# Routing from rows that are not yet normalised, in a decoder layer with experts

### What is the reference?

```python
x = x + hybrid_mixer(...)                  # ends with merged @ w_out; this sum is called x2 below
h = rms_norm(x, ffn_norm_g)
p_grp = softmax(h @ w_coarse + b_coarse)   # 4 groups
p_top, grp = top_k(p_grp, 1)
fine = (h @ w_fine + b_fine).reshape(-1, 4, 8)
fine_sel = fine[grp]                       # the 8 experts of the chosen group
top_logit, local = top_k(fine_sel, 2)
w = softmax(top_logit) * p_top
# per expert: y += combine[:, e] * ((silu(gate) * up) @ w_exp_out[e]),
#   gate, up = split(h @ w_exp_in[e], 2)
x = x + y
```

### What was edited?

The residual sum is written to h2, already in the order in which it is turned, and not back to xs. `turn` takes this unscaled x2, and the reciprocal root of the mean square is applied to the logits together with the bias, in one VectorE operation, so that the bias is no longer a matmul and is now loaded into all 128 rows. ScalarE scales h2 in place afterwards, and the gather waits for that. TensorE's order changes: the first tile's turn stands in the middle of the third part of the projection, its logits ahead of the fourth part, and the first half of the second tile is turned in the middle of the fourth part. Since the projection's sum stays in PSUM, `open_result` adds x to it instead of writing x2. VectorE writes ranks and places before it reads the counts. The path for an overloaded expert (`Else`) is adapted; it does not run with these inputs.

```diff
         w_router = sb("w_router", [P, KD, G + E])
-        b_router = sb("b_router", [1, G + E])
+        b_router = sb("b_router", [P, G + E])
         before = sb("before", [P, P])
...
         s_root2 = sem("root2_ready")
+        s_rstd2 = sem("x2_scales_ready")
         s_h2 = sem("h2_ready")
+        s_x2_back = sem("x2_taken_back")
         s_h2T_ps = sem("h2T_in_psum")
...
+        logits = at(16.25, TT * NL).rearrange("p (a n) -> p a n", a=TT)
+
         def router_ps(a):
...
             return bank(5 + 2 * a)[:, 0:E]
-        count_ps = bank(5)[:, 2 * E:3 * E]
+        count_ps = bank(7)[:, 2 * E:3 * E]
...
             nc.scalar.activation(av, unit(8).rearrange("p (a w) -> p a w", a=TT), ACT.Copy).then_inc(s_free[0], 1)
-            act.dma_start(b_router[0:1, 0:G], b_coarse[0:1, :]).then_inc(s_router_w, 16)
-            act.dma_start(b_router[0:1, G:G + E], b_fine[0:1, :]).then_inc(s_router_w, 16)
+            act.dma_start(b_router[:, 0:G], b_coarse[0:1, :].broadcast_to([P, G])).then_inc(s_router_w, 16)
+            act.dma_start(b_router[:, G:G + E], b_fine[0:1, :].broadcast_to([P, E])).then_inc(s_router_w, 16)
             for half in range(2):
...
                     act.wait_ge(s_x2, 2 * a + half + 1)
-                    nc.scalar.activation(at(14.5 + a + half / 2, W), xs[:, a, half * W:(half + 1) * W], ACT.Square,
+                    nc.scalar.activation(at(14.5 + a + half / 2, W), h2[:, a, half * W:(half + 1) * W], ACT.Square,
                                          accum_out=col(X2_SSQ, 2 * a + half)).then_inc(s_ssq2, 1)
...
+            for a in range(TT):
+                act.wait_ge(s_rstd2, a + 1)
+                act.wait_ge(s_h2T_ps, 2 * a + 2)
+                nc.scalar.activation(h2[:, a, :], h2[:, a, :], ACT.Copy, scale=col(X2_RSTD, a)).then_inc(s_h2, 1)
             for a in range(TT):
...
                             act.wait_ge(s_in_used[1], e + 1)
-                        nc.scalar.activation(d_sil, ps[:, 0:2, 0:FH], ACT.Silu).then_inc(s_sil, 1)
+                        nc.scalar.activation(d_sil, ps[:, 0:2, 0:FH], ACT.Silu, scale=col(X2_RSTD, a)).then_inc(s_sil, 1)
                         act.wait_ge(s_T_ps, e * TT + (a + 1))
...
-            def take_turned(a, gain, turned, done):
-
-                for half in range(2):
+            def take_turned(a, gain, turned, done, halves=(0, 1)):
+
+                for half in halves:
                     k = slice(4 * half, 4 * half + 4)
...
                 dve.wait_ge(s_full, 22 + 2 * a + half)
-                v.tensor_tensor(xs[:, a, c], xs[:, a, c], result(a)[:, c], ALU.add).then_inc(s_x2, 1)
+                v.tensor_tensor(h2[:, a, c].rearrange("x (k p) -> x k p", p=P),
+                                xs[:, a, c].rearrange("x (p k) -> x k p", p=P),
+                                result(a)[:, c].rearrange("x (p k) -> x k p", p=P), ALU.add).then_inc(s_x2, 1)
...
                 dve.wait_ge(s_root2, a + 1)
-                s(v.reciprocal(col(X2_RSTD, a), col(X2_ROOT, a)))
-                ch.settle()
-                scale_rows(h2, a, col(X2_RSTD, a), s_h2, "x (p k) -> x k p")
+                v.reciprocal(col(X2_RSTD, a), col(X2_ROOT, a)).then_inc(s_rstd2, 1)
+                dve.wait_ge(s_rstd2, a + 1)
...
                     return t[:, a, :] if len(t.shape) == 3 else t[:, a:a + 1]
-                lc, lf = router_ps(a)[:, 0:G], router_ps(a)[:, G:NL]
+                lc, lf = logits[:, a, 0:G], logits[:, a, G:NL]
+                dve.wait_ge(s_router_w, 96)
                 dve.wait_ge(s_log_ps, a + 1)
+                t3(logits[:, a, :], router_ps(a), col(X2_RSTD, a), b_router[:], ALU.mult, ALU.add)
                 red(of(r_max), lc, ALU.max)
...
                 s(v.memset(r_i4[:, j:j + 1], j - BIG))
+            take_turned(0, FFNG, s_h2T_ps, s_h2T)
             residual(1, 0)
-            take_turned(0, FFNG, s_h2T_ps, s_h2T)
             choose(0)
+            take_turned(1, FFNG, s_h2T_ps, s_h2T, (0,))
             residual(1, 1)
+            take_turned(1, FFNG, s_h2T_ps, s_h2T, (1,))
             norm2(1)
-            take_turned(1, FFNG, s_h2T_ps, s_h2T)
             choose(1)
...
+            dve.wait_ge(s_rank_ps, 1)
+            for a in range(TT):
+                s(v.scalar_tensor_tensor(out=rank[:, a, :], in0=rank_ps(a), scalar=1.0, in1=sel[:, a, :], op0=ALU.add,
+                                         op1=ALU.mult))
+            ch.settle()
+            place_block(0, rank)
             dve.wait_ge(s_count_ps, 1)
...
             s(v.scalar_tensor_tensor(out=key, in0=count_ps, scalar=32.0, in1=load_key[:], op0=ALU.mult, op1=ALU.add))
-
-            dve.wait_ge(s_rank_ps, 1)
-            for a in range(TT):
-                s(v.scalar_tensor_tensor(out=rank[:, a, :], in0=rank_ps(a), scalar=1.0, in1=sel[:, a, :], op0=ALU.add,
-                                         op1=ALU.mult))
-            ch.settle()
-            place_block(0, rank)
             dve.wait_ge(s_rexp, 2 * TT)
...
                 ch.n = weighed
+                for a in range(TT):
+                    dve.wait_ge(s_scat, TT)
+                    v.tensor_copy(xs[:, a, :], result(a)).then_inc(s_x2_back, 1)
                 by_order()
...
                         dve.wait_ge(s_sil, e * TT + (a + 1))
-                        v.tensor_tensor(d_act.rearrange("p h (b q) -> p h q b", b=2),
-                                        d_sil.rearrange("p h (q b) -> p h q b", b=2),
-                                        ps[:, 0:2, FH:2 * FH].rearrange("p h (q b) -> p h q b", b=2), ALU.mult)\
-                            .then_inc(s_act2, 1)
+                        for f in range(2):
+                            last = v.scalar_tensor_tensor(out=d_act[:, f, :].rearrange("p (b q) -> p q b", b=2),
+                                                          in0=ps[:, f, FH:2 * FH].rearrange("p (q b) -> p q b", b=2),
+                                                          scalar=col(X2_RSTD, a),
+                                                          in1=d_sil[:, f, :].rearrange("p (q b) -> p q b", b=2),
+                                                          op0=ALU.mult, op1=ALU.mult)
+                        last.then_inc(s_act2, 1)
                         if a == 0:
...
-            def turn(a, src, ready, done):
-
-                for k in range(KD):
+            def turn(a, src, ready, done, halves=(0, 1)):
+
+                for k in [4 * half + i for half in halves for i in range(4)]:
                     if k % 4 == 0:
...
-            def router_logits(a):
-                pe.wait_ge(s_h2T, 2 * a + 2)
-                for k in range(KD):
-                    mm(router_ps(a), hT[:, k, a * P:(a + 1) * P], w_router[:, k, :], start=k == 0, stop=False)
-                mm(router_ps(a), ones[0:1, :], b_router[0:1, :], start=False, stop=True).then_inc(s_log_ps, 1)
+            def router_logits(a, halves=(0, 1)):
+                for half in halves:
+                    pe.wait_ge(s_h2T, 2 * a + half + 1)
+                    for k in range(4 * half, 4 * half + 4):
+                        last = mm(router_ps(a), hT[:, k, a * P:(a + 1) * P], w_router[:, k, :], start=k == 0, stop=k == KD - 1)
+                if 1 in halves:
+                    last.then_inc(s_log_ps, 1)
...
                 for c in range(2):
-                    last = mm(result(a)[:, c * 512:(c + 1) * 512], ident[:], xs[:, a, c * 512:(c + 1) * 512], start=True,
+                    last = mm(result(a)[:, c * 512:(c + 1) * 512], ident[:], xs[:, a, c * 512:(c + 1) * 512], start=False,
                               stop=False, skip_group_check=True)
...
             w_out_part(0, 1, range(KD))
-            w_out_part(1, 0, range(KD))
-            turn(0, h2, s_h2, s_h2T_ps)
-            w_out_part(1, 1, range(KD // 2))
+            w_out_part(1, 0, range(KD // 2))
+            turn(0, h2, s_x2, s_h2T_ps)
+            w_out_part(1, 0, range(KD // 2, KD))
             pe.wait_ge(s_router_w, 96)
             router_logits(0)
+            w_out_part(1, 1, range(KD // 2))
+            turn(1, h2, s_x2, s_h2T_ps, (0,))
             w_out_part(1, 1, range(KD // 2, KD))
-
+            router_logits(1, (0,))
             pe.wait_ge(s_sel, 1)
             mm(rank_ps(0), before[:], sel[:, 0, :], start=True, stop=True)
+            turn(1, h2, s_x2, s_h2T_ps, (1,))
+            router_logits(1, (1,))
             open_result(0)
-            turn(1, h2, s_h2, s_h2T_ps)
-            router_logits(1)
             open_result(1)
...
+            pe.wait_ge(s_h2, TT)
             gather(0)
...
+                pe.wait_ge(s_x2_back, TT)
+
                 def dense(e, r, g):
```

More of the change, by code:

```diff
@@ L1157, in _ @@
             place_block(0, rank)
+            dve.wait_ge(s_count_ps, 1)
+            red(most, count_ps, ALU.max)
+            v.tensor_copy(few[0:1, :], most[0:1, :]).then_inc(s_few, 1)
+            dve.wait_ge(s_key, FIXED)
```

(1 more changed line is left out.)

### What did one profiled run look like?

How to read it: one execution, slowest core, us unless ns; L and a number is a source line. 1 busy time by engine, 2 the same in 40 slices (tenths; PEclk the granted TensorE clock), 3 DMA queues, 4 the chain that set the end, 5 groups by cost and what they waited for, 6 DMA issues and landing times.

```text
span 789.6 us, 10195 instructions
## 1 busy us (share of the span) xinstructions
PE 732.6 (93%) x4195; PEld 442.5 (56%) x4195; DVE 233.7 (30%) x568; ACT 123.9 (16%) x246; POOL 15.2 (2%) x35
## 2 busy tenths in 40 slices
PE   7999999999999999999999999999999689879974
PEld 6869944588888884554345344444543434343431
DVE  3546399561204013463112212211111111111111
ACT  2433001133214110110001101001001000000011
POOL 1022000000000000000000000000000000000000
PEclk9999999999999999999999999999999999999989
DMA  9962244353233682589999999999999999999992
GB/s 322 387 235 82 98 158 161 124 197 113 106 107 107 260 379 107 217 308 408 404 402 426 427 432 426 425 427 430 423 430 427 428 426 426 428 428 426 425 430 104
DMA packets 37380, 246.28 MB, mean 312 GB/s; under 512 B 4135, under 2 KB 6356, under 8 KB 25046
## 3 DMA queue, kind: packets, MB, share of 16 engines
q1 hardware_dynamic: 35218, 245.47, 76.5%
q10 hardware_dynamic: 2116, 0.15, 0.2%
HBM read 244.56 MB, written 1.05 MB: 311 GB/s over the span
## 4 chain that ended last, share of the span: by engine, by line
PE 78%; DMA 18%; DVE 2%; ACT 1%; issue 1%; POOL 0%; SPq 0%; POOLq 0%; DVEq 0%
PE ps L1291 18%; PE ps L1533 14%; PE ps L1303 9%; PE ps L1550 7%; DMA ring<-in_w_exp_out_dram 6%; DMA arena<-in_w_exp_in_dram 6%; DMA ring<-in_w_exp_in_dram 6%; PE ps L1315 5%; PE ps L1512 5%; PE ps L1586 5%; PE ps L1464 3%; PE ps L1563 3%; PE ps L1576 2%; PE ps L1334 2%; PE ps L1251 1%; ACT arena L704 1%
## 5 line engine op out<-in xcount | busy, mean ns | idle before, releaser
L1291 PE MATMUL ps<-xs_hT,ring 128*128 128x256 f32 x640 | 140.9, 380 | 1.3 <-DVE xs_hT L770 1.3
L1291 PEld LDWEIGHTS ps<-xs_hT,ring 128*128 128x128 f32 x640 | 120.7, 190 | 18.3 <-DVE xs_hT L770 1.6
L1533 PE MATMUL ps<-ring,arena 128*64 128x512 f32 x352 | 82.1, 613 | 1.9 <-DMA ring<-in_w_exp_in_dram 1.0
L1303 PE MATMUL ps<-ring,xs_hT 128*128 128x512 f32 x160 | 69.2, 592 | 0.0
L1533 PEld LDWEIGHTS ps<-ring,arena 128*64 128x64 f32 x352 | 28.1, 135 | 52.3 <-issue 48.8
L1186 DVE TENSOR_TENSOR arena<-arena,ps 128x256 f32<-128x256 f32 x20 | 12.2, 609 | 140.6 <-ACT arena L697 140.6
L1512 PEld LDWEIGHTS ps<-causal,arena 128*128 128x128 f32 x416 | 48.0, 194 | 8.4 <-issue 8.4
L1533 PE MATMUL ps<-arena 128*64 128x512 f32 x208 | 49.0, 613 | 3.3 <-DMA arena<-in_w_exp_in_dram 3.3
L1303 PEld LDWEIGHTS ps<-ring,xs_hT 128*128 128x128 f32 x160 | 30.2, 190 | 36.9 <-issue 36.8
L1512 PE MATMUL ps<-causal,arena 128*128 128x128 f32 x416 | 50.4, 280 | 0.0
L1586 PE MATMUL ps<-level_mask,chunk_keep 128*128 128x512 f32 x104 | 48.1, 605 | 1.0 <-DVE level_mask L1212 1.0
(11 more groups left out here) (244 smaller groups left out, 614.9 us busy)
## 6 DMA issues: line engine op xcount, KB each, us to landing
ring<-in_w_exp_in_dram SPq DMA_DIRECT2D x35, 2048.0 KB, 34.5
arena<-in_w_exp_in_dram SPq DMA_DIRECT2D x23, 2048.0 KB, 33.7
ring<-in_w_exp_out_dram SPq DMA_DIRECT2D x18, 2048.0 KB, 35.9
ring<-in_w_in_dram SPq DMA_DIRECT2D x14, 2048.0 KB, 10.1
arena<-in_w_exp_out_dram SPq DMA_DIRECT2D x12, 2048.0 KB, 34.3
xs_hT<-in_w_exp_in_dram SPq DMA_DIRECT2D x6, 2048.0 KB, 33.4
ring<-in_w_out_dram SPq DMA_DIRECT2D x2, 2048.0 KB, 8.4
xs_hT<-in_w_exp_out_dram SPq DMA_DIRECT2D x2, 2048.0 KB, 36.6
```

What stands on the lines that cost most here:

```text
L1291: last = mm(o[:, c * S2:(c + 1) * S2], w[:, k, c * P:(c + 1) * P], hT[:, k, :], start=k == 0, stop=k == KD - 1)
L1303: last = mm(o[:, a * W:(a + 1) * W], hT[:, k, a * P:(a + 1) * P], w[:, k, :], start=k == 0, stop=k == KD - 1)
L1533: last = mm(ps[f * CAP:(f + 1) * CAP, 6 + n % 2, :].rearrange("p (g q b) -> p g q b", g=2, b=2), xg[:, k, at_slot:at_slot + CAP], high_col ...
```

### How fast was the old version?

| | before |
|---|---|
| time, median of 3 | 791.98 us |
| the profiled execution's own time / its span | 791.3 / 789.6 us |
| TensorE matmul busy | 732.6 us (93%) |
| VectorE / ScalarE busy | 233.7 / 123.9 us |
| HBM read | 244.56 MB |
| chain that ended last: TensorE / DMA / VectorE | 78% / 18% / 2% |
| 400 to 500 us: TensorE busy, DMA share, GB/s | 94.71 us, 1.00, 424 |
| 500 to 600 us | 95.86 us, 1.01, 427 |
| 600 to 700 us | 80.68 us, 1.01, 428 |

### What did the forecast say?

Bounds: full DMA engines in the expert stage, and the routing chain that starts their stream. Chain 7.4 to about 3.5 us, projection 0.2 us later, leaving 3.6; 3.4 us off the end: 791.98 - 3.4 = 788.6 us, range 786.8 to 790.8.

### What happened to the run time?

The kernel now needs 0.52% less time.

| | before | after |
|---|---|---|
| time, median of 8 | 792.32 us (790.72 to 796.37) | 788.45 us (785.52 to 791.17) |
| profiled execution, own time / span | 791.3 / 789.6 us | 788.79 / 787.1 us |
| projection's last matmul ends | 328.73 us | 329.24 us |
| first operation of the second choice | 336.09 us | 333.06 us |
| `few` written | 340.35 us | 338.79 us |

The ratio is 0.9948 with a 95% interval of 0.9932 to 0.9963, that is 2.9 to 5.4 us faster. The profiled execution of after was 0.53 us late before the changed code began: VectorE's first residual starts at 305.58 us for 305.05 us, and the same lag is there at 21 us. Measured from that residual, the first expert comes 40.19 us behind it before and 36.96 us behind it after: 3.23 us sooner. The projection ends 23.68 us behind it before and 23.66 us after, so the gain lies behind the projection.

What follows compares the result with a forecast made beforehand.

Steps and rivals of the forecast that it cites:

- the load that gates the stream: Expert stage: the twelfth third, issued once the first expert has used its first third, starts the stream; 3.4 us sooner.
- the price of adding x: Routing stage: adding x to the result takes 3.62 us, fills the time of the second choice and ends just before it.
- the chain: From the projection's end to the second tile's choice: 7.4 us before, about 3.5 us after the change.
- the second choice comes 3.6 us sooner: Second tile's choice of experts: what is left after the shorter chain and the later projection end, 3.6 us.
- the projection's end: Put some 0.2 us later, as half a turn goes ahead of it and a bias matmul drops out.
- the early half of the turn: Second tile: only half the turn (about 0.6 us), one copy (0.65 us) and half the logits (about 1 us) follow the residual.
- the end moves with the first expert: Whatever brings the first expert forward brings the stream of loads and the end forward by as much, 3.4 us.
- VectorE's last addition of the residual: Behind the projection, ahead of the last half turn: put at 0.7 us, with squares and root running beside what follows.
- places ahead of counts: VectorE in the second choice: `few` comes at about 338.3 us, for 340.35 us before, even behind the places.

### Why was the prediction right, and where not?

The prediction was 788.6 us (791.98 less 3.4 us), and the kernel took 788.45 us. The size came out, to 0.15 us by luck: the kernel before took 792.32 us in the same measurement, so the change was 3.9 us (2.9 to 5.4 us), and 3.2 us in the traces. Two of the steps behind it, the load that gates the stream and the price of adding x, did not come out.

**The main cause.** The choice of experts for the second tile starts 3.82 us behind the end of the projection instead of 7.36 us, because squares, root and row scaling no longer stand ahead of its logits (the last turn begins 0.05 us behind the last residual, 2.22 us before) and only half of the turn, one copy and half of the logits are left behind it, without the bias matmul (2.66 us from the turn to the choice, 4.41 us before). By this the first expert starts 3.2 us sooner, counted from the first residual (36.96 us behind it, 40.19 us before), and the whole expert stage and the end follow. Shown from the other side: with 2.9 us of idle-filling matmuls put in front of the gather (which picks the experts' rows) and all else kept, the kernel took 791.7 us, the time of the kernel before beside it (791.72 us). Of what was taken out of the chain, only squares and root were put back by themselves (next paragraph); what the row scaling and the bias matmul bring alone no run shows.

**Right: the second choice comes 3.6 us sooner.** Counted from the first residual it comes 3.56 us sooner. Of the two terms behind it, the chain was put at about 3.5 us and measured 3.82 us, and the projection's end was put 0.2 us later and did not move; the two small misses cancel. With squares and root alone put back ahead of the second tile's last turn, this turn came 1.46 us later and the kernel took 791.61 us, no longer faster than before with certainty (ratio 0.9993, 0.9976 to 1.001). The rest of that loss is argued: in its profiled execution TensorE ran at the lower clock behind that turn.

**True of the trace, but not for the placing: the early half of the turn.** The prediction had only half a turn, one copy and half of the logits behind the last residual, with the first half turned inside the projection, and so it was. But the early place brings nothing. With the second tile turned whole again, behind the projection, the kernel took 788.0 us, and the first expert came 0.37 us sooner behind the first residual (36.59 us). TensorE waits for VectorE's last residual anyway, and the first half's turn fits into this wait, as its logits fit into the wait for the last copy; placed early, its 0.44 us delay the projection's end. What lets a half be turned before the tile is complete, early or late, is that the turn takes rows as they come out of the residual.

**Wrong: the gate of the stream of loads.** The prediction said that the twelfth load of 2 MB, released by the first expert, starts the unbroken stream, and that the end follows from this load. With that load alone issued 4.2 us later, the kernel took 786.77 us, no slower than the kernel after. The DMA engines run unbroken only from about 435 us, which a share of 1.00 over 400 to 500 us had hidden; until then they stop again and again for slots (the eleven places that loads go into) that TensorE has yet to free, and a late load mostly fills a later stop (2.3 us of stops from 385 to 435 us became 0.1 us). Nor was it the eleventh load: with the counts that it waits for read later, so that it was issued 1.7 us later against the first expert in the profiled execution, the kernel took 786.79 us. What ties the end to the routing is TensorE's pace: one and the same load, at about 435 us, goes out 91.07 us behind the start of the first expert in the kernel before, in the kernel after, and in the one with the first expert held back. The forecast "the end moves with the first expert" was right for this other reason. With each window's shortfall against 427 GB/s counted as lost time, the DMA engines lose 9.6 us between 330 and 435 us before and 6.8 us after, 2.8 us less, near the shift of the first expert in the two profiled executions (2.70 us). In all eight profiled executions, of the two kernels and six variants, the start of the first expert less this loss lies between 335.1 and 336.2 us, while the start itself ranges from 342.54 to 347.45 us.

**Misread: the addition of x.** The prediction took 3.62 us for its price and let it fill the time of the second choice. Those 3.62 us were half of it, 4 matmuls, while the granted clock between 335 and 340 us was 0.66; the other half had taken 1.96 us ahead of the turn. After the change all 8 stand behind the second tile's logits and take 3.68 us at full clock, so that the number fitted by luck. They take 5.38 us or more when TensorE is at 1.2 GHz for part of the time, which five of the seven profiled executions of the changed kernel and its variants show, and then they end behind the choice: the first expert comes 38.10 us behind the first residual instead of 36.96 us (5.38 us), or 39.77 us (6.59 us, with half of the logits slow as well, 1.57 us for 1.08 us). This is a cost that the new order brings in some executions; how often it comes in those without a trace is not shown. Before, the half that ran at the low clock ended just as the choice did. The Trainium skill, "TensorE: Matmul & The Clock Gate", section "What's actually happening", says that the full clock is a state that activity releases, and that how many matmuls run slow at a kernel's start varies between runs of one kernel. The traces here are in line with it for a stage in the middle of one, with 3.68, 5.38 and 6.59 us for the same eight matmuls behind the same order of work, though in kernels that differ in a line or two elsewhere.

**Missed, small: the residual.** The prediction kept 0.7 us for VectorE's last addition of the residual. It reads both its operands in steps of four elements now, one from PSUM, and takes 1.07 us for 0.69 us. In the kernel before, the same step on the row scaling, from SBUF alone, cost 0.69 us for 0.48 us. The Trainium skill, "Advanced Engine Details and Errata", section "Memory Cachelines", states 16-byte lines in SBUF and a penalty where each access meets another line. Four float32 elements are 16 bytes, so the reads from SBUF of both steps fall under it, and both traces agree; what the reads from PSUM add to the 0.38 us is not separated.

**Right: places ahead of counts brings nothing by itself.** It entered the sum with nothing, and with the counts read first again the kernel took 788.77 us, while VectorE took up the ranks 0.03 us after they were there, as it does with the places first (0.04 us).

### What carries over to other kernels?

When a stream of loads is full at the end of a kernel, look for the moment from which it is unbroken, not for its first gap: the loads ahead of that moment have slack, and a wait of theirs can cost nothing, while the engine that frees their slots has none, and a wait of its own moves the end. Measure a stage's shift between two executions from an event that the change doesn't touch, since 0.5 us of other origin sat in front of this one. And before a duration enters a sum, divide it by its count and compare with the same instruction elsewhere: 3.62 us for four matmuls beside 1.96 us for four others says that the first ran at half the clock for most of its time.

### What did the runs show of the hardware?

- The same eight matmuls of 128x512 took 3.68, 5.38, 6.30 and 6.59 us in executions of nearly the same program; the granted clock of that stretch was 1.00, or between 0.50 and 0.92 in windows of 5 us. Ahead of it TensorE had waited 0.78 us for VectorE's last copy, both where the clock fell (5.38 and 6.59 us) and in the kernel after, where it stayed at 1.00 (3.68 us); with squares and root put back ahead of the turn it had waited 1.58 and 0.85 us (6.30 us).
- In the profiled execution of every one of these kernels the DMA engines moved 426 to 428 GB/s in each window of 50 us from 450 to 750 us, while TensorE was busy for 38 to 49 us of each.
